# Opening modulation products in two column groups of TensorE, and the scale factors formed behind two scaled tiles

**Profile.** How to read it: one execution, slowest core, us unless ns; L and a number is a source line. 1 busy time by engine, 2 the same in 40 slices (tenths; PEclk the granted TensorE clock), 3 DMA queues, 4 the chain that set the end, 5 groups by cost and what they waited for, 6 DMA issues and landing times.

```text
span 4647.6 us, 46411 instructions
## 1 busy us (share of the span) xinstructions
PE 4468.6 (96%) x18980; PEld 2407.2 (52%) x18980; DVE 2438.3 (52%) x4040; ACT 1277.3 (27%) x2010; POOL 51.7 (1%) x74
## 2 busy tenths in 40 slices
PE   8998999999998999999999999999999999999997
PEld 3554666645444666544457645555544444444443
DVE  6677556633476566326972322333543555556554
ACT  2004444523015445213012402333300311110033
POOL 1000000000000000000000000000000000000000
PEclk9999999999999999999999999999999999999998
DMA  7212000021111000200111010000012211111112
GB/s 266 86 59 86 1 1 1 1 104 55 41 72 46 1 1 1 76 23 23 41 37 32 23 32 23 14 14 19 19 46 65 71 38 44 45 46 64 45 50 68
DMA packets 49459, 207.12 MB, mean 45 GB/s; under 512 B 4897, under 2 KB 4897, under 8 KB 46689
## 3 DMA queue, kind: packets, MB, share of 16 engines
q1 hardware_dynamic: 36512, 142.62, 9.3%
q0 software_dynamic: 12736, 61.54, 3.5%
HBM read 185.27 MB, written 18.87 MB: 44 GB/s over the span
## 4 chain that ended last, share of the span: by engine, by line
PE 91%; DVE 5%; ACT 3%; issue 1%; DMA 0%; POOL 0%; ACTq 0%; DVEq 0%; PEld 0%; PEldq 0%; SPq 0%; POOLq 0%
PE psum L2391 20%; PE psum L695 9%; PE psum L1232 7%; PE psum L1410 5%; PE psum L2071 5%; PE psum L1260 5%; PE psum L1662 5%; PE psum L1246 4%; PE psum L399 3%; PE psum L2345 3%; PE psum L1775 2%; PE psum L1765 2%; PE psum L2357 2%; PE psum L2087 2%; PE psum L1802 2%; PE psum L704 1%
## 5 line engine op out<-in xcount | busy, mean ns | idle before, releaser
L2391 PE MATMUL psum<-arena 128*128 128x512 f32 x2184 | 937.9, 592 | 0.9 <-DVEq L382 0.9
L2391 PEld LDWEIGHTS psum<-arena 128*128 128x128 f32 x2184 | 414.8, 190 | 523.2 <-issue 521.9
L695 PE MATMUL psum<-arena 128*128 128x512 f32 x952 | 410.0, 592 | 0.0
L2696 DVE TENSOR_TENSOR arena<-arena,psum 128x512 f32<-128x512 f32 x280 | 192.2, 686 | 397.3 <-PE psum L2391 388.7
L1232 PE MATMUL psum<-arena 64*128 64x512 f32 (+3 forms) x1200 | 383.1, 531 | 7.4 <-ACT arena L1187 5.8
L1329 DVE TENSOR_REDUCE arena<-psum 128x1 f32<-128x1280 f32 (+1 forms) x216 | 290.6, 1367 | 116.9 <-PE psum L1232 116.9
L1246 PE MATMUL psum<-arena 128*128 128x128 f32 x1968 | 299.8, 279 | 28.1 <-ACT arena L1303 12.9
L1246 PEld LDWEIGHTS psum<-arena 128*128 128x128 f32 x1968 | 225.9, 141 | 173.3 <-issue 110.6
L695 PEld LDWEIGHTS psum<-arena 128*128 128x128 f32 x952 | 180.9, 190 | 223.8 <-issue 222.2
L1298 ACT ACTIVATE arena<-psum,arena 128x1280 f32<-128x1280 f32 (+1 forms) x216 | 265.0, 1232 | 110.5 <-DVE arena L1329 110.5
L1303 ACT ACTIVATE arena<-psum 128x512 f32<-128x512 f32 x294 | 170.1, 596 | 327.5 <-PE psum L1246 327.3
(11 more groups left out here) (293 smaller groups left out, 5110.7 us busy)
## 6 DMA issues: line engine op xcount, KB each, us to landing
arena<-stream SPq DMA_DIRECT2D x228, 512.0 KB, 3.7
arena<-mod_t POOLq DMA_DIRECT2D x32, 512.0 KB, 4.8
arena<-mod_w POOLq DMA_DIRECT2D x4, 2048.0 KB, 25.8
arena<-stream SPq DMA_DIRECT2D x6, 1024.0 KB, 10.2
arena<-x SPq DMA_DIRECT2D x4, 1280.0 KB, 16.3
gated<-arena POOLq DMA_DIRECT2D x4, 1280.0 KB, 4.7
arena<-gated SPq DMA_DIRECT2D x1, 5120.0 KB, 15.1
arena<-x POOLq DMA_DIRECT2D x2, 2048.0 KB, 20.3
```

Of the source, the lines that this page charges most:

```text
L695: last = nc.tensor.matmul(ps(PROJECT_BANKS[p], 512), lhsT=lhsT(k), rhs=rhs(k), start=k == 0, stop=k == 3)
L2391: last = nc.tensor.matmul(ps(pair_bank(j, p), HALF), lhsT=lhsT(k), rhs=rhs(k), start=k == 0, stop=k == nk - 1)
L2696: step(nc.vector.tensor_tensor(out, a, b, op), ev)
```

**Old kernel.**

| what | us |
|---|---|
| median of 3 runs | 4653.23 (4652.1 to 4653.98) |
| profiled execution, its own time | 4649.42 |
| its span | 4647.6 |
| TensorE busy in it | 4468.6 (96%) |
| first product on TensorE starts (L467) | 17.26 |
| one copy of a chunk out of PSUM by ScalarE (L490) | 0.59 |
| variance on VectorE begins (L437) / first scaled tile begins (L534) | 42.97 / 48.38 |
| the 16 transposes on TensorE (L472), begin and length | 50.50, 1.15 |
| bias added to the turned products begins (L550) | 54.00 |
| first block on TensorE (L596), begin and length | 56.54, 19.07 |

**Task.**

```python
shift, scale, gate = jnp.split(jax.nn.silu(c) @ w_mod + b_mod, 3, axis=-1)
shift_c, scale_c, gate_c = jnp.split(jax.nn.silu(c_ctx) @ w_mod + b_mod, 3, axis=-1)
h = rms_norm(x, norm_w) * (1.0 + scale[:, None, :]) + shift[:, None, :]
hc = rms_norm(ctx, norm_w) * (1.0 + scale_c) + shift_c
p = h @ w_in
...
```

**Change tried.** Odd tiles of `w_mod` go to PSUM rows 64 and 65 (a second column group of TensorE), even ones stay in rows 0 and 1. ScalarE copies both pairs of rows, 32 transposes turn them into two banks, and VectorE adds the two halves in two steps. VectorE scales two tiles, not four, before it forms the gains; the others follow between the affine steps. The name `SUM_BEHIND` stands for the 3 that was there.

```diff
--- before.py
+++ after.py
@@ -447,12 +447,13 @@
     MOD_TILES = [(0, j) for j in range(16, 24)] + [(1, j) for j in range(24)]
 
     SQUARE_SUM_AT = VECS_AT + 2 * D
+    SUM_BEHIND = 3
     assert SQUARE_SUM_AT + TC <= RAW_AT
 
     def pe_open(t):
         t.eng.wait_ge(act_to_pe.sem, t.next(act_to_pe))
         for c in range(MODCHUNKS):
-            if c == 3:
+            if c == SUM_BEHIND:
                 for s in range(2):
                     t.next(squares[s], KD // 2)
                     t.eng.wait_ge(squares_used[s].sem, KD // 2)
@@ -464,12 +465,14 @@
             if c >= 3:
                 t.eng.wait_ge(mod_moved.sem, t.next(mod_moved))
             for k in range(KD):
-                last = nc.tensor.matmul(ps(c % 3 * 512, 512, 0, 2), lhsT=con("vec", 2, off=2 * k),
-                                        rhs=sb(MODW_AT + c * MODW + k * 512, 512), start=k == 0, stop=k == KD - 1)
+                row = 64 * (k % 2)
+                last = nc.tensor.matmul(ps(c % 3 * 512, 512, row, row + 2), lhsT=con("vec", 2, off=2 * k),
+                                        rhs=sb(MODW_AT + c * MODW + k * 512, 512), start=k < 2, stop=k >= KD - 2)
             last.then_inc(mod_done.sem, 1)
         t.eng.wait_ge(mod_moved.sem, t.next(mod_moved, 3))
         for j in range(16):
-            last = nc.tensor.transpose(ps(BANK7 + 2 * j, 2), sb(MODROW_AT + j * P, P, 0, 2), con("ident", 2, 0, 2))
+            for bank, row in ((BANK7, 0), (BANK6, 64)):
+                last = nc.tensor.transpose(ps(bank + 2 * j, 2), sb(MODROW_AT + j * P, P, row, row + 2), con("ident", 2, row, row + 2, off=row))
         last.then_inc(mod_turned.sem, 1)
 
     def act_open(t):
@@ -487,7 +490,9 @@
 
         def move(c):
             t.eng.wait_ge(mod_done.sem, t.next(mod_done))
-            nc.scalar.activation(sb(MODROW_AT + c * 512, 512, 0, 2), ps(c % 3 * 512, 512, 0, 2), ACT.Copy).then_inc(mod_moved.sem, 1)
+            for row in (0, 64):
+                last = nc.scalar.activation(sb(MODROW_AT + c * 512, 512, row, row + 2), ps(c % 3 * 512, 512, row, row + 2), ACT.Copy)
+            last.then_inc(mod_moved.sem, 1)
         for k in range(KD):
             square(k)
         for c in range(MODCHUNKS - 1):
@@ -540,25 +545,28 @@
                 last = nc.vector.tensor_scalar(sb(H_AT + k * TC + c0, n), sb(H_AT + k * TC + c0, n), sb(GAIN_AT + 2 * k + v),
                                                sb(gains(0) + 2 * k + v), ALU.mult, ALU.add)
             last.then_inc(h_odd.sem, 1)
-        for k in range(KD // 2):
+        for k in range(2):
             scale(k)
         t.eng.wait_ge(mod_turned.sem, t.next(mod_turned))
         t.eng.wait_ge(params_in.sem, t.next(params_in))
         t.eng.wait_ge(consts_in.sem, t.next(consts_in))
-        turned_mod = ps(BANK7, 32).rearrange("p (j v) -> p j v", v=2)
-        for v in range(2):
-            last = nc.vector.tensor_tensor(mod_columns(0, 0, 16, v), turned_mod[:, :, v], con("b_mod", 16), ALU.add)
-        last.then_inc(dve_step.sem, 1)
-        t.eng.wait_ge(dve_step.sem, t.next(dve_step))
+        for n, bank in enumerate((BANK7, BANK6)):
+            turned_mod = ps(bank, 32).rearrange("p (j v) -> p j v", v=2)
+            for v in range(2):
+                m = mod_columns(0, 0, 16, v)
+                last = nc.vector.tensor_tensor(m, turned_mod[:, :, v], m if n else con("b_mod", 16), ALU.add)
+            last.then_inc(dve_step.sem, 1)
+            t.eng.wait_ge(dve_step.sem, t.next(dve_step))
         t.eng.drain()
         dve_gains(0)
         t.eng.drain().then_inc(gains_ready.sem, 1)
         t.eng.wait_ge(gains_ready.sem, t.next(gains_ready))
         for k in range(1, KD, 2):
+            if k + 1 < KD:
+                scale(k + 1)
             affine(k)
-            if k + 3 < KD:
-                scale(k + 3)
-                scale(k + 4)
+            if k + 2 < KD:
+                scale(k + 2)
 
     def dve_mod_rest(t):
 
```

**Effect.** The edit hardly moved the run time (-0.16%).

The changed kernel takes 4644.93 us (median of 20 runs, 4640.88 to 4646.95) against 4652.25 us (20 runs, 4647.33 to 4654.01). The ratio is 0.9984, interval 0.9978 to 0.999: 7.3 us less, where 4.0 was forecast, and 0.07 us under the range. The forecast was counted from 4653.23 us, the median of 3 runs of the kernel before; the median of 20 is 1.0 us lower. Within 0.2% was the likeliest class and is the one that came.

The account below looks back on a forecast made before the run. TensorE is busy for 96% of the span, but the change acts only on the first 57 us: 2 to 4 us from products plus about 1.5 from order, 3.5 to 5.5 less, taken as 4: 4649.2 us, range 4645.0 to 4653.2.

Parts of the forecast that it names:

- the two column groups overlap: Products of `w_mod` in the opening: two column groups run at the same time, so a chunk's TensorE time halves.
- the chunks then wait for their transfers: Opening: chunks wait for landings, third ends at 36.5 to 38.5 us, root comes 2 to 4 us earlier.
- The lower clock: Opening, part of the slower case: waits between chunks leave TensorE at its lower clock, first records 852 ns, later 429.
- strongest case for a slower kernel: Opening: lower clock, column groups that don't overlap, extra copies and transposes costing 2 us, giving 4655 us.
- The order of scaling: Ahead of the gains: two tiles fewer save 2.9 us, late turned products eat about 1, leaving about 1.5 us.
- Everything later is shifted alone: After the opening: all later work only moves earlier by the 3.5 to 5.5 us, as TensorE runs on without a wait.

**Why the prediction fell short.**

The change made the kernel 7.3 us faster (4652.25 to 4644.93 us, ratio 0.9984, interval 0.9978 to 0.999, that is 4.7 to 10.2 us). The main cause is the opening, where the first block on TensorE starts 5.2 us earlier (56.54 to 51.34 us): 2.7 us because the products of `w_mod` end earlier, 2.5 because two scaled tiles fewer stand ahead of the gains. The rest that has a place, 1.6 us, is no work of the opening: the longer program moves a fetch of instructions away from the last store. Together 6.8 us; the other 0.5 lies within the interval. The prediction had 4 us less, 4649.2 us with a range of 4645.0 to 4653.2. Two steps failed: the gain of the new order was put 1 us too low, and the end of the kernel was taken as merely shifted, where it became 1.6 us shorter. By themselves they would have left the time inside the range; it fell 0.07 us below because the forecast was also counted from 4653.23 us, the median of 3 runs, and 20 runs gave 4652.25.

- **That the two column groups overlap** was right. A chunk on TensorE takes 3.60 us at full clock and took 7.03. The Trainium skill ("TensorE: Matmul & The Clock Gate", Part 3: Packing small matmuls) gives 2.38 times for three column tiles; here two give 1.95.
- **That the chunks then wait for their transfers** was right. The second and third chunk began at 25.7 and 32.5 us (forecast about 25 and 33), the third ended at 37.8 (36.5 to 38.5), and the root came 2.7 us earlier (2 to 4). That the size came out owes something to luck: the third chunk landed half a microsecond ahead of its forecast and then ran in part at the lower clock. At the 3.60 us of the others it would have ended at about 36.1 us, an estimate, 0.4 ahead of the forecast's earliest. With the even rows' products ordered ahead of the odd ones a chunk took 5.32 us at full clock, and the first block still began at 51.1, since the third chunk then took as long as with overlap at the lower clock. With TensorE's wait ahead of the third chunk filled, that chunk took 3.60 us, the product with ones began 0.89 us earlier and the first block 0.56.
- **The lower clock** stood in the prediction only as part of its strongest case for a slower kernel, beside groups that don't overlap and 2 us of extra copies and transposes. It came without them: behind a wait of 3.3 us the third chunk took 5.30 us in place of 3.60, at a granted clock of 0.77 to 0.81. The groups overlapped, and the kernel got faster.
- **The order of scaling was mis-sized.** It was put at 1.5 us, since the second copy and 16 more transposes were to make the turned products late and eat 1 us of the 2.9. Measured, from the root's end to the affine step, it is 6.28 us before (54.66 - 48.38) and 3.77 after (49.46 - 45.69), so 2.5. Doubling the transposes cost 0.34 us (1.49 against 1.15), not 1.15, so the turned products were there 2.7 us after the root, not 3 to 4, at 48.42, just ahead of the two scaled tiles at 48.58. In other traces of the same 32 transposes they took 1.16 to 1.87 us, and at 1.87, in two traces with two tiles scaled first, they ended VectorE's wait, 0.25 us late. With the order alone changed the first block began 2.15 us earlier; with the groups alone, 2.9.
- **"Everything later is shifted alone" failed.** The prediction let what follows the opening move without getting shorter. In the kernel before, a packet of 16384 bytes of instructions is moved while the last stores run; they land in 6.1 us, and the kernel ends 9.04 us after the last issue. With the second column group that packet is moved between 4600 and 4610 us, well ahead of the last stores; these land in 4.7, and the kernel ends after 7.4. Nothing but 16 transposes that nobody reads, added to the kernel before, moved the packet and gave the 7.45 us; that kernel took 4650.24 us against 4652.03, which alone would not decide it, since the interval of -6.0 to +2.3 us holds no difference too. The Trainium skill ("Runtime: NRT & Kernel Launch", Instruction fetch mechanics) has instructions come in blocks of 16 KiB by a DMA queue of the engine's own, and calls the cost of a boundary "mostly hidden". The packet's size agrees, 16384 bytes; hidden it was not in the one place where a store of the critical path ran beside it.
- **What stays open.** The changed kernel with its first block held back to 56.56 us, where the kernel before has it, took 4649.33 us against 4652.73; the end accounts for 1.6 of these 3.4, for the rest no place was found. Nor is it shown why the stores end 1.6 us later beside a packet that takes about 0.9 us itself. The open rest is no more than the scatter of one program: two traces of the changed kernel left the first block 2.4 us apart, at clocks that fell at other waits, and 20 runs of it spread over 6.1 us.

**What to carry to other kernels.**

When TensorE runs small products faster than their operands land, the early chunks need only be done before the next arrives; speed is worth something in the last chunk that others wait for, and there the wait ahead of it can cost part of it through the clock (5.30 us against 3.60). Then look at what follows: half of the opening's gain came from taking two 1.4 us scalings out of the way of a small result that others wait for. A gain of some microseconds in a kernel of milliseconds has to be followed to the last store, since instruction packets share the DMA engines with it, and their place changes with the length of the program. Compare such kernels by medians of many runs beside a chain matched from trace to trace, as one pair of traces (3.8 us here) can miss half of what the medians say (7.3 us); a third trace shows which of the two is the odd one.

**What had not been expected of the hardware.**

- With an instruction packet during the last stores their median time to landing is 6.1 us, where it is 4.7 without; 16 more transposes on TensorE were enough to move it out.
- Waits of the same length don't cost the same. Two of 2.05 and 2.09 us late in the kernel kept a granted clock of 1.00 in one trace, and the stretch around them had 0.89 in another, which cost 3.4 us; seven more traces lost the same. In the opening the clock fell behind a wait of 1.99 us in one trace and stayed full behind one of 2.42 us, ahead of the same chunk, in another. Over 20 runs of the changed kernel, the three with a mean granted clock of 0.989 took 4642.5 us in the mean, the 16 with 0.988 took 4645.0.
- Products of two column groups in blocks of four each, not in turn, ran beside each other only where the blocks met: 5.32 us a chunk, against 3.60 in turn and 7.03 in one group.
